# Convolution stage of a two-block network: only the pads of the gated input are cleared, and the output projection waits channel tile by channel tile

## Chip, cores and metric

One core of one Trainium2 chip. The metric is the device time of one execution in microseconds (us); less is better. Engines: TensorE (PE), VectorE (DVE), ScalarE (ACT), GpSimd (POOL), SyncE (SP).

## What is computed

A two-layer block (gated linear attention with retention, then a dense or a mixture-of-experts SwiGLU) is followed by a two-layer block with adaptive norms. In that second block, layer 0 has a gated short convolution as its mixer, and this is the only part that the change touches. It runs on 256 tokens of the sequence and 256 tokens of a context (512 in all, never mixed), with 1024 channels:

```
h_x = h_x + 0.5 * mx[2] * ffn1(pre(h_x, g_norm[0, 0], mx[0], mx[1]))        # "ffn00"
nx  = pre(h_x, g_norm[0, 1], mx[3], mx[4])                                  # norm 6
b_gate, c_gate, u = jnp.split(nx @ w_in, 3, axis=-1)                        # "conv_cu", "conv_b"
ox  = (b_gate * conv3_centred(c_gate * u, conv_w)) @ w_out                  # taps; "conv_out"
h_x = h_x + mx[5] * ox                                                      # the same for the context
h_x = h_x + 0.5 * mx[8] * ffn2(pre(h_x, g_norm[0, 2], mx[6], mx[7]))        # norm 7, "ffn01"
```

`conv3_centred` is a convolution of width 3 along the tokens, channel by channel, with a zero token ahead of the first and behind the last one of each of the two sequences.

## The kernel before

All activations lie channel-major: 8 tiles of 128 channels (`KD = 8`) by 512 tokens (`BOTH`). Every fp32 product is made of three passes (`passes`, L1313): both operands are split into a high part in `fp32r` and the rest, and TensorE computes high x high, low x high and high x low.

**Weights** stream in panels of 8 (or 11) tiles of 128x128. SP loads each panel into one of four slots of `raw` (L380) as soon as the low part of the panel that was there is made. `split_hi` on ScalarE (L422 to L428, an ACTIVATE of 128x1024) makes `whi`, `split_lo` on VectorE (L714 to L721, a TENSOR_TENSOR of 128x1024) makes `wlo`. Both run `AHEAD = 3` panels ahead of TensorE, and each waits until TensorE has used the panel four before (`panel_used`). TensorE waits for `lo_split` ahead of each panel.

**Order of the stage.** Norm 6 (L750, L466) makes the channel tiles of `h_hi` and `h_lo` one after the other. TensorE follows it in `first_tiles` (L1367): four output tiles at once, channel tile `k` by channel tile, two channel tiles to a panel, so that the fourth panel of `conv_cu` is needed at `k = 6`. The fourth panel is the first one whose split comes after norm 6 on ScalarE and VectorE. In between VectorE has one instruction of its own, the fill of the whole buffer `zc` with zeros (L1263). `zc` is 128 x 8 channel tiles x 2 sequences x 258 tokens; the products fill the 256 middle tokens of each (L1269), so that only the first and last token of each sequence have to be zero.

`linear` (L1379) then does the other 12 panels of `conv_cu`, the 8 of `conv_b` and the 8 of `conv_out`, one output tile to a panel: 8 channel tiles x 3 passes = 24 matmuls of 128x512. For `conv_cu`, ScalarE copies one output tile of each pair out of PSUM (L615) and VectorE multiplies it with the other into `zc` (L1269).

**Behind `conv_b`** the engines work by pairs of channel tiles (L1272 to L1289, L616 to L621). Per pair VectorE does two `split_lo`, then for each tile `k` three instructions for the taps (L1279, L1281 twice), a wait until TensorE has finished tile `k` of `conv_b`, and the product with it into `stage_b` (L1284, semaphore `y_ready`). ScalarE does two `split_hi` and for each tile the high part `y_hi` (L621, semaphore `y_hi`). At the end of the pair VectorE subtracts twice for `y_lo` (L1288) and raises `evacuated`. Before `conv_out`, TensorE waits for all four pairs at once (L1598), and then runs `linear("conv_out", ...)` in a loop of two rounds of four panels. `linear_out` (L461 on ScalarE, L808 on VectorE) adds its output to `X`, with the squares of norm 7 beside it.

Queues: `raw` comes through SP's queue, the modulation weights (`ada`) through POOL's; in the convolution stage only SP's is in use.

Of the kernel before, what the change touches and what calls it, by code (L numbers as in the profile page):

```python
# [19 lines left out]
F32 = mybir.dt.float32  # L20
# [3 lines left out]
ALU = mybir.AluOpType  # L24
ACT = mybir.ActivationFunctionType
# [5 lines left out]
KD = D // PART  # L31
SEQ = 256
CTX = 256
BOTH = SEQ + CTX
# [17 lines left out]
USED0 = 1  # L52
AHEAD = 3
# [14 lines left out]
P0, G0 = {}, {}  # L68
# [9 lines left out]
def width(q):  # L78

    return (KD if q in NARROW else PANEL) * PART  # L80
# [84 lines left out]
def build(nc, wstream, adastream, c_rows, vecs, consts, xT, ctxT, pos, w_ga, w_alpha, router, out, last="end"):  # L165
    ctx = ExitStack()
    with ctx:
        def sb(name, shape, dt=F32, stack=ctx):
            return stack.enter_context(nc.sbuf_tensor(name, shape, dt))

        def sem(name):
            return ctx.enter_context(nc.semaphore(name))
# [13 lines left out]
        stage_a = sb("stage_a", [PART, 2, BOTH])  # L186
        stage_b = sb("stage_b", [PART, 2, BOTH])
# [17 lines left out]
        with ExitStack() as s:  # L205
# [5 lines left out]
            with ExitStack() as s2:  # L211
                zc = sb("zc", [PART, KD, 2, SEQ + 2], F32, s2)
                y_hi = sb("y_hi", [PART, KD, BOTH], F32R, s2)
                y_lo = sb("y_lo", [PART, KD, BOTH], F32R, s2)
# [23 lines left out]
        PS = ctx.enter_context(nc.psum_tensor("PS", [PART, 8, 512], F32))  # L238
# [5 lines left out]
        def V(name, i, n=1):  # L244
            return vec[:, VEC[name][0] + i:VEC[name][0] + i + n]
# [44 lines left out]
        hi_split, lo_split = sem("hi_split"), sem("lo_split")  # L290
        panel_used = sem("panel_used")
# [3 lines left out]
        evacuated = sem("evacuated")  # L295
# [11 lines left out]
        def S(name):  # L307
            if name not in named:
                named[name] = sem(name)
            return named[name]  # L310
# [31 lines left out]
        def runs(name):  # L342
            return last == "end" or ORDER.index(name) < ORDER.index(last)
# [69 lines left out]
        def _(act):  # L413
# [8 lines left out]
            def split_hi(q, dp=0, n=None):  # L422

                n = n or width(q)
                act.wait_ge(raw_in[q % SLOTS], 16 * (q // SLOTS + 1) + 16 // SLOTS * dp)
                if q >= SLOTS - 1:
                    act.wait_ge(panel_used, USED0 + q - SLOTS + 1 + dp)
                nc.scalar.activation(whi[:, q % SLOTS, 0:n], raw[:, q % SLOTS, 0:n], ACT.Copy).then_inc(hi_split, 1)  # L428
# [26 lines left out]
            def roots(n):  # L455

                w = NORMS[n][0] // PART
                act.wait_ge(ms_ready, n + 1)
                nc.scalar.activation(root[:, 0:w], ms[:, 0:w], ACT.Sqrt).then_inc(root_ready, 1)
# [145 lines left out]
            if runs("conv_cu"):  # L605
                roots(6)
                modulate(6)
                for f in range(KD):
                    q = P0["conv_cu"] + 2 * f
                    split_hi(q + AHEAD)  # L610
                    split_hi(q + AHEAD + 1)
                    act.wait_ge(panel_used, USED0 + max(q + 2, P0["conv_cu"] + 4))
                    if f >= 2:
                        act.wait_ge(evacuated, G0["conv_cu"] + f - 1)
                    nc.scalar.activation(stage_a[:, f % 2, :], PS[:, 2 * (f % 2), :], ACT.Copy).then_inc(S("conv_c"), 1)  # L615
                for f in range(KD):  # L616
                    split_hi(P0["conv_b"] + f + AHEAD)
                    if f % 2:
                        for k in (f - 1, f):
                            act.wait_ge(S("y_ready"), k + 1)  # L620
                            nc.scalar.activation(y_hi[:, k, :], stage_b[:, k % 2, :], ACT.Copy).then_inc(S("y_hi"), 1)  # L621
                linear_out("conv_out", BOTH)
            if runs("ffn01"):
                roots(7)
# [6 lines left out]
            if runs("mla"):  # L631
                roots(9)
                modulate(9)
                p0, g0 = P0["mla"], G0["mla"]
# [70 lines left out]
        def _(dve):  # L705
            step = [0]

            def link(ins):

                step[0] += 1  # L710
                ins.then_inc(dve_step, 1)
                dve.wait_ge(dve_step, step[0])

            def split_lo(q, dp=0, n=None):  # L714

                n = n or width(q)
                dve.wait_ge(hi_split, q + 1 + dp)
                if q >= SLOTS - 1:
                    dve.wait_ge(panel_used, USED0 + q - SLOTS + 1 + dp)
                nc.vector.tensor_tensor(wlo[:, q % SLOTS, 0:n], raw[:, q % SLOTS, 0:n], whi[:, q % SLOTS, 0:n].bitcast(F32),  # L720
                                        ALU.subtract).then_inc(lo_split, 1)  # L721
# [528 lines left out]
            def gate(l, w):  # L1250
                return lambda t, s: gate2[:, l, w, t, s:s + 1]
# [8 lines left out]
                mods2(0, (1, 2))  # L1260
            if runs("conv_cu"):
                norm(6)
                link(nc.vector.memset(zc[:, :, :, :], 0.0))  # L1263
                for f in range(KD):
                    q = P0["conv_cu"] + 2 * f
                    split_lo(q + AHEAD)
                    split_lo(q + AHEAD + 1)
                    dve.wait_ge(S("conv_c"), f + 1)
                    nc.vector.tensor_tensor(zc[:, f, :, 1:SEQ + 1], stage_a[:, f % 2, :].rearrange("p (s t) -> p s t", s=2),  # L1269
                                            PS[:, 2 * (f % 2) + 1, :].rearrange("p (s t) -> p s t", s=2), ALU.mult).then_inc(evacuated, 1)  # L1270
                dve.wait_ge(evacuated, G0["conv_cu"] + KD)
                for f in range(KD):  # L1272
                    split_lo(P0["conv_b"] + f + AHEAD)
                    if f % 2 == 0:
                        continue
                    for k in (f - 1, f):

                        t = stage_a[:, k % 2, :].rearrange("p (s t) -> p s t", s=2)
                        link(nc.vector.tensor_scalar(t, zc[:, k, :, 0:SEQ], V("conv", k), None, ALU.mult))  # L1279
                        for tap in (1, 2):  # L1280
                            link(nc.vector.scalar_tensor_tensor(out=t, in0=zc[:, k, :, tap:tap + SEQ], scalar=V("conv", KD * tap + k),  # L1281
                                                                in1=t, op0=ALU.mult, op1=ALU.add))
                        dve.wait_ge(panel_used, USED0 + P0["conv_b"] + k + 1)
                        nc.vector.tensor_tensor(stage_b[:, k % 2, :], stage_a[:, k % 2, :], PS[:, 2 * (k // 2 % 2) + k % 2, :],  # L1284
                                                ALU.mult).then_inc(S("y_ready"), 1)
                    for k in (f - 1, f):
                        dve.wait_ge(S("y_hi"), k + 1)
                        ins = nc.vector.tensor_tensor(y_lo[:, k, :], stage_b[:, k % 2, :], y_hi[:, k, :].bitcast(F32), ALU.subtract)  # L1288
                    ins.then_inc(evacuated, 1)  # L1289
                linear_out("conv_out", BOTH, gate(0, 1))  # L1290
            if runs("ffn01"):
                norm(7)
# [17 lines left out]
        def _(pe):  # L1310
            mm = nc.tensor.matmul

            def passes(o, left, right, start, stop):  # L1313

                mm(o, left[0], right[0], start=start, stop=False)  # L1315
                mm(o, left[0], right[1], start=False, stop=False)  # L1316
                return mm(o, left[1], right[0], start=False, stop=stop)  # L1317

            def weights(q, tile):
                w = slice(PART * tile, PART * tile + PART)  # L1320
                return whi[:, q % SLOTS, w], wlo[:, q % SLOTS, w]
# [57 lines left out]
            def linear(name, n, T, src, first=0):  # L1379

                p0, g0 = P0[name], G0[name]
                with nc.tensor.Fori(first // 4, n // 4) as i:
                    for j in range(4):
                        if j % 2 == 0:
                            pe.wait_ge(evacuated, g0 + j // 2 - 1 + 2 * i)
                        pe.wait_ge(lo_split, p0 + j + 1 + 4 * i)
                        for k in range(KD):
                            ins = passes(PS[:, j, 0:T], weights(p0 + j, k), (src[0][:, k, 0:T], src[1][:, k, 0:T]),
                                         k == 0, k == KD - 1)
                        ins.then_inc(panel_used, 1)  # L1390
# [202 lines left out]
            if runs("conv_cu"):  # L1593
                norm(6)
                first_tiles(6, "conv_cu", (h_hi[BOTH], h_lo[BOTH]), (BOTH,) * 4)
                linear("conv_cu", 16, BOTH, (h_hi[BOTH], h_lo[BOTH]), first=4)
                linear("conv_b", 8, BOTH, (h_hi[BOTH], h_lo[BOTH]))
                pe.wait_ge(evacuated, G0["conv_b"] + 4)  # L1598
                linear("conv_out", 8, BOTH, (y_hi, y_lo))
            for n, name in ((7, "ffn01"), (8, "ffn10")):  # L1600
                if runs(name):
                    norm(n)
# [258 lines left out]
```

## Time and profile before

| what | value |
|---|---|
| median of 3 runs | 3238.17 us (3237.45 to 3241.3) |
| the profiled execution's own time | 3237.93 us |
| its span | 3236.3 us |
| mean granted TensorE clock | 0.961 of full speed |
| TensorE matmul busy | 3055.3 us, 94% of the span |
| VectorE busy | 1977.7 us, 61% |
| ScalarE busy | 1238.3 us, 38% |
| DMA | 510.77 MB, mean 158 GB/s |

The span is the time from the first to the last instruction that the profiler saw; the execution's own time is 1.6 us longer. Times inside the trace count from the span's start. The convolution stage lies between about 1835 and 2034 us, about 200 us of the span. The granted clock is given in parts of full speed: 1.00 is 2.4 GHz and 0.50 is 1.2 GHz.

### The profile page before, as it was taken

How to read it: one execution, taken by the hardware profiler on the slowest of the kernel's cores; microseconds unless marked ns; L12 is line 12 of the kernel's file. 1: busy time of each engine (PE TensorE's matmuls, PEld its weight loads, DVE VectorE, ACT ScalarE, POOL GpSimd, SP SyncE). 2: the span in 40 equal slices, each digit the busy share in tenths (PEclk: the TensorE clock that was granted, in tenths of full speed). 3: DMA queues.
4: the chain of work that ended last, by engine and by line, in shares of the span. 5: the costliest groups of instructions: out<-in, count | busy, mean ns of one | idle time of the engine just before them, and what ended most of it. 6: DMA issues, size and time to landing. Idle time of an engine off the chain costs nothing.

```text
span 3236.3 us, 49492 instructions
## 1 busy us (share of the span) xinstructions
PE 3055.3 (94%) x18548; PEld 2681.2 (83%) x18548; DVE 1977.7 (61%) x2667; ACT 1238.3 (38%) x1510; POOL 118.0 (4%) x227
## 2 busy tenths in 40 slices
PE   4889998899999999989999999999999999977999
PEld 3779997689999999988888777888888888763899
DVE  5767767556666666657757525564656646544555
ACT  3425444244444454435232322423224232411544
POOL 0000000000000000000000000000000000000000
PEclk9979999889999999989999999999999999977999
DMA  7646765436666666644545233343434435210355
GB/s 278 235 131 229 266 212 183 134 108 198 200 210 201 201 196 200 198 155 146 176 141 177 86 105 99 106 160 122 162 133 133 159 127 163 72 33 0 124 189 164
DMA packets 118696, 510.77 MB, mean 158 GB/s; under 512 B 12848, under 2 KB 16304, under 8 KB 118336
## 3 DMA queue, kind: packets, MB, share of 16 engines
q1 hardware_dynamic: 83936, 381.99, 35.4%
q0 software_dynamic: 32112, 117.45, 11.2%
q10 hardware_dynamic: 2544, 9.96, 0.8%
q8 instruction: 62, 1.02, 0.1%
q14 instruction: 42, 0.34, 0.0%
HBM read 508.31 MB, written 1.05 MB: 157 GB/s over the span
## 4 chain that ended last, share of the span: by engine, by line
PE 89%; DVE 6%; ACT 3%; issue 1%; DMA 1%; ACTq 0%; DVEq 0%
PE PS L1315 24%; PE PS L1317 24%; PE PS L1316 24%; PE PS L1426 3%; PE PS L1427 3%; PE PS L1430 3%; PE PS L1326 1%; DMA ada_first<-in_adastream 1%; ACT h_hi L476 1%; PE PS L1340 1%; PE PS L1706 1%; DVE wlo L720 1%; ACT whi L428 1%; PE PS L1705 1%; ACT stage_b L476 1%
## 5 line engine op out<-in xcount | busy, mean ns | idle before, releaser
L720 DVE TENSOR_TENSOR wlo<-raw,whi 128x1408 fp32r<-128x1408 f32 (+1 forms) x556 | 844.5, 1541 | 342.5 <-ACT whi L428 341.8
L428 ACT ACTIVATE whi<-raw 128x1408 fp32r<-128x1408 f32 (+1 forms) x556 | 726.4, 1313 | 816.8 <-PE PS L1317 739.8
L1315 PE MATMUL PS<-h_hi,whi 128*128 128x256 f32 (+1 forms) x3200 | 1017.8, 318 | 5.9 <-DVE h_lo L1056 3.2
L1317 PE MATMUL PS<-h_hi,wlo 128*128 128x256 f32 (+1 forms) x3200 | 1017.0, 318 | 0.0
L1316 PE MATMUL PS<-h_lo,whi 128*128 128x256 f32 (+1 forms) x3200 | 1017.0, 318 | 0.0
L1315 PEld LDWEIGHTS PS<-h_hi,whi 128*128 128x128 f32 x3200 | 603.3, 189 | 56.4 <-issue 9.2
L1317 PEld LDWEIGHTS PS<-h_hi,wlo 128*128 128x128 f32 x3200 | 603.3, 189 | 46.8
L1316 PEld LDWEIGHTS PS<-h_lo,whi 128*128 128x128 f32 x3200 | 603.3, 189 | 46.8
L1316 PE MATMUL PS<-hid_lo,whi 128*128 128x256 f32 (+1 forms) x1584 | 505.9, 319 | 0.0
L1315 PE MATMUL PS<-hid_hi,whi 128*128 128x256 f32 (+1 forms) x1584 | 505.9, 319 | 0.0
L1317 PE MATMUL PS<-hid_hi,wlo 128*128 128x256 f32 (+1 forms) x1584 | 505.9, 319 | 0.0
L1317 PEld LDWEIGHTS PS<-hid_hi,wlo 128*128 128x128 f32 x1584 | 298.7, 189 | 24.2
L1315 PEld LDWEIGHTS PS<-hid_hi,whi 128*128 128x128 f32 x1584 | 298.7, 189 | 24.1
L1316 PEld LDWEIGHTS PS<-hid_lo,whi 128*128 128x128 f32 x1584 | 298.7, 189 | 24.1
L850 DVE TENSOR_TENSOR stage_b<-stage_a,PS 128x256 f32<-128x256 f32 (+1 forms) x198 | 100.9, 509 | 343.1 <-ACT stage_a L502 341.0
L741 DVE SCALAR_TENSOR_TENSOR ada<-ada,cond 128x1024 f32<-128x1024 f32 x222 | 271.6, 1223 | 35.5 <-DMA ada<-in_adastream 13.1
L741 DVE SCALAR_TENSOR_TENSOR PS<-ada,cond 128x1024 f32<-128x1024 f32 x144 | 177.0, 1229 | 7.0 <-DVE ada L741 7.0
L1426 PE MATMUL PS<-h_hi,whi 128*128 128x256 f32 (+1 forms) x576 | 171.7, 320 | 3.4 <-DVE gates L1080 1.8
L1427 PE MATMUL PS<-h_hi,wlo 128*128 128x256 f32 (+1 forms) x576 | 171.3, 320 | 0.0
L853 DVE TENSOR_TENSOR hid_lo<-stage_b,hid_hi 128x256 fp32r<-128x256 f32 (+1 forms) x198 | 101.9, 515 | 109.9 <-ACT hid_hi L505 109.9
L505 ACT ACTIVATE hid_hi<-stage_b 128x256 fp32r<-128x256 f32 (+1 forms) x198 | 96.9, 489 | 170.1 <-DVE stage_b L850 170.1
L502 ACT ACTIVATE stage_a<-PS 128x256 f32<-128x256 f32 (+1 forms) x198 | 88.6, 447 | 179.5 <-PE PS L1317 165.1
(299 smaller groups left out, 2641.3 us busy)
## 6 DMA issues: line engine op xcount, KB each, us to landing
raw<-in_wstream SPq DMA_DIRECT2D x436, 704.0 KB, 4.7
ada<-in_adastream POOLq DMA_DIRECT2D x222, 512.0 KB, 4.4
raw<-in_wstream SPq DMA_DIRECT2D x120, 512.0 KB, 3.8
ada_first<-in_adastream ACTq DMA_DIRECT2D x6, 1536.0 KB, 23.1
con<-in_consts SPq DMA_DIRECT2D x1, 1031.5 KB, 18.3
X<-in_xT SPq DMA_DIRECT2D x1, 1024.0 KB, 14.0
X<-in_ctxT SPq DMA_DIRECT2D x1, 1024.0 KB, 5.9
cond<-in_c_rows POOLq DMA_DIRECT2D x1, 1024.0 KB, 7.9
```

Of the source, the lines that this page charges most:

```text
L428: nc.scalar.activation(whi[:, q % SLOTS, 0:n], raw[:, q % SLOTS, 0:n], ACT.Copy).then_inc(hi_split, 1)
L505: nc.scalar.activation(hid_hi[T][:, u, :], stage_b[:, u % 2, 0:T], ACT.Copy).then_inc(hid_hi_done, 1)
L720: nc.vector.tensor_tensor(wlo[:, q % SLOTS, 0:n], raw[:, q % SLOTS, 0:n], whi[:, q % SLOTS, 0:n].bitcast(F32), ALU.subtract).then_inc(lo_s ...
L741: nc.vector.scalar_tensor_tensor(out=waste, in0=weights, scalar=1.0, in1=cond[:, k, :], op0=ALU.mult, op1=ALU.mult, accum_out=col).then_in ...
L850: nc.vector.tensor_tensor(stage_b[:, u % 2, 0:T], stage_a[:, u % 2, 0:T], PS[:, 2 * (u % 3) + 1, 0:T], ALU.mult).then_inc(evacuated, 1)
L853: nc.vector.tensor_tensor(hid_lo[T][:, u, :], stage_b[:, u % 2, 0:T], hid_hi[T][:, u, :].bitcast(F32), ALU.subtract).then_inc(hid_ready, 1)
L1315: mm(o, left[0], right[0], start=start, stop=False)
L1316: mm(o, left[0], right[1], start=False, stop=False)
L1317: return mm(o, left[1], right[0], start=False, stop=stop)
L1426: mm(bank, left[0], right[0], start=k == 0, stop=False)
L1427: mm(bank, left[1], right[0], start=False, stop=False)
L1430: ins = mm(bank, left[0], right[1], start=False, stop=k == KD - 1)
```

## The change

Three edits. (1) VectorE clears only the first and the last token of each sequence in `zc`: two MEMSETs of 128 x 16 elements in place of one of 128 x 4128. (2) Behind `conv_b`, ScalarE and VectorE go tile by tile instead of pair by pair. ScalarE makes `y_hi` of tile `k` right behind each `split_hi`; VectorE does one `split_lo`, the taps of tile `k`, `y_lo` of the tile before, and then the product with `conv_b`. `y_lo` of an even tile raises the new semaphore `y_even`, that of an odd one `evacuated`. (3) TensorE doesn't wait for all of `y` before `conv_out`. The first four panels are written out, and in the first of them it waits ahead of each channel tile for that tile's `y_lo`; the other four stay in the loop.

```diff
--- before.py
+++ after.py
@@ -615,10 +615,8 @@
                     nc.scalar.activation(stage_a[:, f % 2, :], PS[:, 2 * (f % 2), :], ACT.Copy).then_inc(S("conv_c"), 1)
                 for f in range(KD):
                     split_hi(P0["conv_b"] + f + AHEAD)
-                    if f % 2:
-                        for k in (f - 1, f):
-                            act.wait_ge(S("y_ready"), k + 1)
-                            nc.scalar.activation(y_hi[:, k, :], stage_b[:, k % 2, :], ACT.Copy).then_inc(S("y_hi"), 1)
+                    act.wait_ge(S("y_ready"), f + 1)
+                    nc.scalar.activation(y_hi[:, f, :], stage_b[:, f % 2, :], ACT.Copy).then_inc(S("y_hi"), 1)
                 linear_out("conv_out", BOTH)
             if runs("ffn01"):
                 roots(7)
@@ -1260,7 +1258,9 @@
                 mods2(0, (1, 2))
             if runs("conv_cu"):
                 norm(6)
-                link(nc.vector.memset(zc[:, :, :, :], 0.0))
+                for pad in (0, SEQ + 1):
+                    ins = nc.vector.memset(zc[:, :, :, pad:pad + 1], 0.0)
+                link(ins)
                 for f in range(KD):
                     q = P0["conv_cu"] + 2 * f
                     split_lo(q + AHEAD)
@@ -1269,24 +1269,25 @@
                     nc.vector.tensor_tensor(zc[:, f, :, 1:SEQ + 1], stage_a[:, f % 2, :].rearrange("p (s t) -> p s t", s=2),
                                             PS[:, 2 * (f % 2) + 1, :].rearrange("p (s t) -> p s t", s=2), ALU.mult).then_inc(evacuated, 1)
                 dve.wait_ge(evacuated, G0["conv_cu"] + KD)
-                for f in range(KD):
-                    split_lo(P0["conv_b"] + f + AHEAD)
-                    if f % 2 == 0:
-                        continue
-                    for k in (f - 1, f):
-
-                        t = stage_a[:, k % 2, :].rearrange("p (s t) -> p s t", s=2)
-                        link(nc.vector.tensor_scalar(t, zc[:, k, :, 0:SEQ], V("conv", k), None, ALU.mult))
-                        for tap in (1, 2):
-                            link(nc.vector.scalar_tensor_tensor(out=t, in0=zc[:, k, :, tap:tap + SEQ], scalar=V("conv", KD * tap + k),
-                                                                in1=t, op0=ALU.mult, op1=ALU.add))
-                        dve.wait_ge(panel_used, USED0 + P0["conv_b"] + k + 1)
-                        nc.vector.tensor_tensor(stage_b[:, k % 2, :], stage_a[:, k % 2, :], PS[:, 2 * (k // 2 % 2) + k % 2, :],
-                                                ALU.mult).then_inc(S("y_ready"), 1)
-                    for k in (f - 1, f):
-                        dve.wait_ge(S("y_hi"), k + 1)
-                        ins = nc.vector.tensor_tensor(y_lo[:, k, :], stage_b[:, k % 2, :], y_hi[:, k, :].bitcast(F32), ALU.subtract)
-                    ins.then_inc(evacuated, 1)
+
+                def y_low(k):
+                    dve.wait_ge(S("y_hi"), k + 1)
+                    nc.vector.tensor_tensor(y_lo[:, k, :], stage_b[:, k % 2, :], y_hi[:, k, :].bitcast(F32),
+                                            ALU.subtract).then_inc(evacuated if k % 2 else S("y_even"), 1)
+
+                for k in range(KD):
+                    split_lo(P0["conv_b"] + k + AHEAD)
+                    t = stage_a[:, k % 2, :].rearrange("p (s t) -> p s t", s=2)
+                    link(nc.vector.tensor_scalar(t, zc[:, k, :, 0:SEQ], V("conv", k), None, ALU.mult))
+                    for tap in (1, 2):
+                        link(nc.vector.scalar_tensor_tensor(out=t, in0=zc[:, k, :, tap:tap + SEQ], scalar=V("conv", KD * tap + k),
+                                                            in1=t, op0=ALU.mult, op1=ALU.add))
+                    if k:
+                        y_low(k - 1)
+                    dve.wait_ge(panel_used, USED0 + P0["conv_b"] + k + 1)
+                    nc.vector.tensor_tensor(stage_b[:, k % 2, :], stage_a[:, k % 2, :], PS[:, 2 * (k // 2 % 2) + k % 2, :],
+                                            ALU.mult).then_inc(S("y_ready"), 1)
+                y_low(KD - 1)
                 linear_out("conv_out", BOTH, gate(0, 1))
             if runs("ffn01"):
                 norm(7)
@@ -1595,8 +1596,20 @@
                 first_tiles(6, "conv_cu", (h_hi[BOTH], h_lo[BOTH]), (BOTH,) * 4)
                 linear("conv_cu", 16, BOTH, (h_hi[BOTH], h_lo[BOTH]), first=4)
                 linear("conv_b", 8, BOTH, (h_hi[BOTH], h_lo[BOTH]))
-                pe.wait_ge(evacuated, G0["conv_b"] + 4)
-                linear("conv_out", 8, BOTH, (y_hi, y_lo))
+                p0 = P0["conv_out"]
+                for j in range(4):
+                    if j % 2 == 0:
+                        pe.wait_ge(evacuated, G0["conv_out"] + j // 2 - 1)
+                    pe.wait_ge(lo_split, p0 + j + 1)
+                    for k in range(KD):
+                        if j == 0:
+                            if k % 2:
+                                pe.wait_ge(evacuated, G0["conv_b"] + k // 2 + 1)
+                            else:
+                                pe.wait_ge(S("y_even"), k // 2 + 1)
+                        ins = passes(PS[:, j, :], weights(p0 + j, k), (y_hi[:, k, :], y_lo[:, k, :]), k == 0, k == KD - 1)
+                    ins.then_inc(panel_used, 1)
+                linear("conv_out", 8, BOTH, (y_hi, y_lo), first=4)
             for n, name in ((7, "ffn01"), (8, "ffn10")):
                 if runs(name):
                     norm(n)
```

## Rows read from the trace of the kernel before

**Rows 1.** Page, part 1: busy time, share and instructions by engine.
```profile
PE 3055.3 (94%) x18548; PEld 2681.2 (83%) x18548; DVE 1977.7 (61%) x2667; ACT 1238.3 (38%) x1510; POOL 118.0 (4%) x227
```

**Rows 2.** Waits in 1835 to 2045 us: us in total, times, longest.
```profile
PE PS L1315 <- DVE y_lo L1288: 3.9, 1, 3.9
PE PS L1360 <- DVE wlo L720: 3.9, 1, 3.9
```

**Rows 3.** Timeline, first pause: start us, us, engine, line, what, [idle before <-releaser].
```profile
1852.20 2.00 ACT L428 ACTIVATE whi<-raw 128x1024 fp32r<-128x1024 f32 x2
...
1852.34 0.69 DVE L775 TENSOR_TENSOR h_lo<-stage_b,h_hi 128x512 fp32r<-128x512 f32 x1 [1.28 <-ACT stage_b L476]
...
1853.65 1.10 PE L1364 MATMUL PS<-h_lo,whi 128*128 128x512 f32 x4
1853.84 3.50 DVE L1263 MEMSET zc<- 128x4128 f32 x1 [0.81 <-ACT whi L428]
1857.37 2.36 DVE L720 TENSOR_TENSOR wlo<-raw,whi 128x1024 fp32r<-128x1024 f32 x2
...
1858.65 0.79 PE L1360 MATMUL PS<-h_hi,whi 128*128 128x512 f32 x1 [3.90 <-DVE wlo L720]
...
1865.05 0.39 PE L1361 MATMUL PS<-h_hi,wlo 128*128 128x512 f32 x1
...
1868.81 0.50 PE L1315 MATMUL PS<-h_hi,whi 128*128 128x512 f32 x1 [1.49 <-DVE zc L1269]
...
1869.15 0.39 PE L1316 MATMUL PS<-h_lo,whi 128*128 128x512 f32 x1
```

**Rows 4.** VectorE groups by form, the fills: busy us, mean ns, idle before.
```profile
L1263 DVE MEMSET zc<- 128x4128 f32 x1 | 3.5, 3498 | 0.8 <-ACT whi L428 0.8
...
L984 DVE MEMSET mix<- 128x1536 f32 x2 | 2.7, 1338 | 0.5 <-issue 0.5
```

**Rows 5.** Windows: us, busy by engine, PEclk, DMA share, GB/s.
```profile
1865.00:1881.00 16.00, 14.51 (x62) 11.38 (x62) 6.02 (x7) 5.63 (x8) 0.00 (x0) 1.00 0.42 133
1858.60:1865.00 6.40, 6.35 (x15) 5.00 (x16) 1.14 (x1) 0.00 (x0) 0.00 (x0) 0.51 0.54 164
1985.40:1991.20 5.80, 5.74 (x14) 4.56 (x15) 1.17 (x1) 0.00 (x0) 0.00 (x0) 0.51 0.32 90
```

**Rows 6.** Timeline, TensorE, second pause.
```profile
1981.13 0.40 PE L1317 MATMUL PS<-h_hi,wlo 128*128 128x512 f32 x1
1985.46 0.79 PE L1315 MATMUL PS<-y_hi,whi 128*128 128x512 f32 x1 [3.93 <-DVE y_lo L1288]
...
1991.16 0.40 PE L1316 MATMUL PS<-y_lo,whi 128*128 128x512 f32 x1
```

**Rows 7.** Timeline, VectorE, the stage behind `conv_b`.
```profile
1938.21 1.23 DVE L720 TENSOR_TENSOR wlo<-raw,whi 128x1024 fp32r<-128x1024 f32 x1 [0.31 <-ACT whi L428]
1943.35 1.22 DVE L720 TENSOR_TENSOR wlo<-raw,whi 128x1024 fp32r<-128x1024 f32 x1 [3.91 <-ACT whi L428]
...
1946.59 0.69 DVE L1284 TENSOR_TENSOR stage_b<-stage_a,PS 128x512 f32<-128x512 f32 x1
1947.19 0.48 DVE L1279 TENSOR_SCALAR stage_a<-zc,vec 128x512 f32<-128x512 f32 x1
```

**Rows 8.** Timeline, ScalarE, the same stage.
```profile
1942.26 1.06 ACT L428 ACTIVATE whi<-raw 128x1024 fp32r<-128x1024 f32 x1 [4.13 <-PE PS L1317]
1947.31 0.64 ACT L621 ACTIVATE y_hi<-stage_b 128x512 fp32r<-128x512 f32 x1 [3.99 <-DVE stage_b L1284]
1950.00 0.63 ACT L621 ACTIVATE y_hi<-stage_b 128x512 fp32r<-128x512 f32 x1 [2.06 <-DVE stage_b L1284]
1950.54 1.05 ACT L428 ACTIVATE whi<-raw 128x1024 fp32r<-128x1024 f32 x1
```

**Rows 9.** Chain that ended last, second pause: start us, us, what.
```profile
1983.74 0.64 ACT y_hi L621
1984.40 0.70 DVE y_lo L1288
```

## Prediction

> **What bounds the kernel now.** I began with the page: TensorE is busy for 94% of the span, VectorE for 61%, ScalarE for 38% [rows 1]. So an edit pays where TensorE stands still, and hardly anywhere else. The second view is the list of waits over the convolution stage. TensorE stands still twice there for 3.9 us: once for `wlo` in `first_tiles`, once for `y_lo` ahead of `conv_out` [rows 2]. These are the two places the diff touches. The third view is the timeline around each.
>
> *First pause.* TensorE starts the last four matmuls of channel tile 5 at 1853.65 and the next at 1858.65 [rows 3]. At full clock a matmul of 512 columns follows the last after 0.234 us (14.51 us busy with 62 matmuls in the window at clock 1.00 [rows 5]), so it was due at 1853.65 + 4 x 0.234 = 1854.59. Lost: 4.06 us. The fourth panel's `wlo` is late because VectorE starts it at 1857.37, behind the fill of `zc`, while ScalarE's `whi` for it (the first of the two in the 2.00 us from 1852.20) was there near 1853.26 (one takes 1.06 [rows 3, 8]). The pause has a second price. The granted clock is 0.51 in the window after it [rows 5], that is 1.2 GHz, and 15 matmuls take from 1858.65 to 1865.05, 6.40 us where 15 x 0.234 = 3.51 would do. Lost: another 2.89 us. Together **6.95 us**.
>
> *Second pause.* `conv_b` ends with a matmul at 1981.13, the next was due at 1981.36, and came at 1985.46: 4.10 us. Again the clock is at 0.51 after it [rows 5]; 13 matmuls take from 1985.46 to 1991.16 [rows 6], 5.70 us for 3.04. Lost: 2.66 us. Together **6.76 us**. What TensorE waited for is the tail of the last pair: taps, product, `y_hi`, `y_lo`.
>
> **The change, part by part.**
>
> *(1) The fill.* It shows 3.50 us with 0.81 us of idle time ahead of it [rows 3]. Is that idle time part of it? The group of the smaller fills says yes: 2 x 1536 elements in 2.7 + 0.5 us is 1.04 ns an element, and 3.50 + 0.81 over 4128 elements is 1.04 as well, while without the idle time the two are 0.87 and 0.85 [rows 4]. VectorE was free at 1852.34 + 0.69 = 1853.03, and 1853.03 + 4.31 is just where `wlo` starts. Neither reading is proved, as ScalarE's `whi` is named as releaser. By my reading the two small fills (2 x 16 elements, 0.1 to 0.2 us with their link) end near 1853.2, ahead of `whi`. `wlo` then starts at 1853.30, ends near 1854.53, and the pause is gone. If instead the 0.81 us stay, `wlo` starts at about 1854.0 and TensorE pauses for some 0.7 us. I take 0, the end of the range that the two fills' rows agree on, and keep 0.7.
>
> The Trainium skill has a rule for this (VectorE: DVE Perf Modes, section "Zero memsets can be issued as uint32 (trn2)"): a memset takes one cycle per element whatever the type. By it, at that page's 0.96 GHz, 4128 elements take an estimated 4.3 us: the 3.50 us with the 0.81 ahead of them, and the sum is the one above; by the row's 3.50 us alone the gain would be 0.7 us less.
>
> What is late next in `first_tiles`? `h_lo` of the last tile was ready at 1853.03 and the fifth panel's `wlo` would follow at about 1855.7; TensorE needs them after 1857. The wait for the first product into `zc` (idle until 1868.81 [rows 3]) hangs on TensorE itself and moves along unchanged. SP issues its reloads when `wlo` is made; that is now 4 us earlier, while TensorE wants them 7 us earlier, and they were already there long before use. No new DMA is added. Gain of part 1: **6.95 us**.
>
> *(2) Tile by tile behind `conv_b`.* No instruction is added, but the order makes one closed chain. Product `k` on VectorE releases `y_hi` `k` on ScalarE, and queued behind that is `split_hi` for the next panel; VectorE's `split_lo` waits for it, and behind that are the taps of tile `k + 1`, `y_lo` of tile `k` and product `k + 1`. Its length, from starts to starts: product to `y_hi` 1946.59 to 1947.31 = 0.72; `y_hi` to the next `split_hi` 1950.00 to 1950.54 = 0.54; that to `split_lo` 1942.26 to 1943.35 = 1.09; `split_lo` and taps to the product 1943.35 to 1946.59 = 3.24; `y_lo`, priced as the like-sized product, 1946.59 to 1947.19 = 0.60 [rows 7, 8]. Sum **6.19 us**. TensorE makes a tile in 24 x 0.234 = 5.62. So the chain slips 0.57 us a tile.
>
> Product 0 can start when TensorE is done with tile 0, at 1942.26 (ScalarE's release [rows 8]); its taps, behind the `split_lo` of 1938.21, are ready at 1941.45. Product 7 then starts at 1942.26 + 7 x 6.19 = 1985.59. The slip doesn't stop TensorE inside `conv_b`: PSUM of tile 4 is wanted at 1942.26 + 3 x 5.62 = 1959.1 and is freed by `y_lo` 1, at 1942.26 + 2 x 6.19 + 0.1 = 1954.7, and panels are split more than 5 us ahead.
>
> *(3) Waits of `conv_out` tile by tile.* TensorE goes on at 1981.36 if `y_lo` 5 is there: 1942.26 + 6 x 6.19 - 0.60 + 0.70 = 1979.5, so it is. Channel tile `k` is due at 1981.36 + k x 0.703. Tile 6 is due at 1985.58 and `y_lo` 6 ends at 1985.59 - 0.60 + 0.70 = 1985.69: 0.1 us. Tile 7 is due at 1986.28; `y_lo` 7 starts 0.72 + 0.66 (`y_hi` to `y_lo`, 1983.74 to 1984.40 [rows 9]) behind product 7 and ends 0.70 later, at 1987.67. With 0.1 us to TensorE (0.05 behind `wlo` in the first pause, 0.36 behind `y_lo` in the second) it starts at about 1987.77: a pause of **1.50 us**, and 0.11 for a slow first matmul (1868.81 to 1869.15 is 0.34 [rows 3]). Does it cost clock? The nearest row is the idle 1.49 us ahead of 1868.81, and the window around it shows 1.00 [rows 3, 5]; so I take nothing. Bounds: nothing, and the 2.66 us of the second pause. Gain of parts 2 and 3: 6.76 - 1.61 = **5.15 us**. Writing out four panels adds no matmul, and `first_tiles`, written out too, keeps its 0.234 us.
>
> **Sum.** 6.95 + 5.15 = 12.1 us off the profiled execution's 3237.93 gives 3225.8. The median of the runs lies 0.24 above it, so I say **3226.1 us**. Behind the stage everything hangs on TensorE and moves along.
>
> **Rivals.**
>
> *A, the short pause drops the clock.* For: both long pauses did it. Against: a pause of the same size didn't. Price 2.66: gain 9.4, **3228.7 us**. The Trainium skill knows such a mechanism (TensorE: Matmul & The Clock Gate, section "A second HAM failure mode: psum-queue depth-cycling"): frequent small idle times between groups of matmuls make the clock swing. That speaks against waiting tile by tile, and by it the time would be this rival's; so far the trace, with 1.00 around its short pause, doesn't bear it out.
>
> *B, the chain is longer than its rows.* 0.3 us more a tile is 2.1 us at product 7: a pause of 3.6 us, near enough to 3.9 to pay the 2.66 too. Gain 12.1 - 2.1 - 2.7 = 7.3, **3230.9 us**; without the clock, 3228.2.
>
> *C, the chain keeps pace* (the slip isn't there, for instance since waits overlap better than the sums say). No pause in `conv_out`: gain 13.7, **3224.5 us**.
>
> *D, given back later.* The kernel's mean clock is 0.96, so there are other stretches at 1.2 GHz. Shifted by 12 us they can turn out longer or appear anew; two new ones (2.9 + 2.7) leave 6.5: about **3231.7 us**, the edge of no change.
>
> *E, slower.* Place: the first panels of `conv_out`. If the waits keep the clock at 1.2 GHz, each matmul costs 0.427 - 0.234 = 0.193 us more (0.427 from the 6.40 us for 15). It decides from 12.1 / 0.193 = 63 matmuls, 2.6 panels. All eight would cost 192 x 0.193 = 37 us: **3263 us**. Against it: waits stand only in the first panel, 24 matmuls, and the clock came back after 15 and 13.
>
> **How the numbers follow.** A measurement of this kernel can tell about 0.2% (6.5 us) from no change, so 3231.7 is the bound. Forecast 0.55, A 0.17, B 0.10, C 0.07, D 0.08, E 0.03. Faster: the forecast, A, B and C, 0.89, less 0.01 for a B beyond its price: 0.88. Same: D and that: 0.09. Slower: E, 0.03. The range goes from C with 1 us for the runs' spread, 3223.3, to 3231.3 on the side of B: the forecast with its 0.7 and A lie inside; most of D and E are left out.
>
> **What would show it.** The fill's row is replaced by two short ones, `wlo` starts at 1853.3, no idle time on TensorE ahead of L1360 and clock 1.00 through 1855 to 1866: part 1. Products behind `conv_b` 6.2 us apart against 5.62 for TensorE: the chain. One idle of about 1.5 us ahead of the eighth channel tile of `conv_out`, clock 1.00: part 3. A product spacing of 5.6, a `wlo` at 1854 or a clock near 0.5 in `conv_out` would each prove a step wrong.

## Result, and the profile after

Over 12 runs of each, side by side, the changed kernel takes 3232.53 us (median, 3226.72 to 3247.45) and the kernel before 3241.45 (3235.14 to 3247.16). The ratio is 0.9974, 95% interval 0.9962 to 0.9987: faster by 4.2 to 12.3 us. The predicted time was 3226.1 us, the range ended at 3231.3. The 12.1 us forecast lie inside the interval of the ratio, at its far end; the time itself lies outside the range.

The stage did what was forecast. First the timeline of the changed kernel where the first pause was (start us, us, engine, line, what, idle before):

```profile
1857.79 0.69 DVE L773 TENSOR_TENSOR h_lo<-stage_b,h_hi 128x512 fp32r<-128x512 f32 x1 [1.28 <-ACT stage_b L476]
1858.44 0.10 DVE L1262 MEMSET zc<- 128x16 f32 x2
1858.79 2.36 DVE L718 TENSOR_TENSOR wlo<-raw,whi 128x1024 fp32r<-128x1024 f32 x2 [0.25 <-DVE zc L1262]
```
```profile
1859.10 1.10 PE L1365 MATMUL PS<-h_lo,whi 128*128 128x512 f32 x4
1860.07 0.50 PE L1361 MATMUL PS<-h_hi,whi 128*128 128x512 f32 x1
...
1867.44 0.50 PE L1316 MATMUL PS<-h_hi,whi 128*128 128x512 f32 x1 [1.49 <-DVE zc L1269]
```

The two fills take 0.10 us, `wlo` starts 1.00 us behind the start of the last `h_lo`, and TensorE goes on 0.97 us after the start of its last four matmuls (four of them take 0.94); in the kernel before it was 5.00 us [rows 3]. The wait for the first product into `zc` is again 1.49 us. Then the timeline of TensorE where the second pause was, and the windows over both places and over a third one that is told below:

```profile
1979.76 0.39 PE L1318 MATMUL PS<-h_hi,wlo 128*128 128x512 f32 x1
1979.99 0.39 PE L1316 MATMUL PS<-y_hi,whi 128*128 128x512 f32 x1
...
1984.23 0.50 PE L1316 MATMUL PS<-y_hi,whi 128*128 128x512 f32 x1
...
1984.80 0.40 PE L1318 MATMUL PS<-y_hi,wlo 128*128 128x512 f32 x1
1986.21 0.50 PE L1316 MATMUL PS<-y_hi,whi 128*128 128x512 f32 x1 [1.01 <-DVE y_lo L1275]
```
```profile
1858.00:1867.40 9.40, 7.95 (x34) 5.89 (x32) 3.60 (x6) 3.06 (x4) 0.00 (x0) 1.00 0.36 112
1980.00:1990.00 10.00, 8.99 (x38) 6.76 (x37) 7.96 (x11) 2.86 (x4) 0.00 (x0) 1.00 0.27 79
2791.50:2798.40 6.90, 6.90 (x41) 6.90 (x41) 1.19 (x4) 0.95 (x2) 0.00 (x0) 0.62 0.01 2
```

`conv_out` follows `conv_b` without a gap (1979.76 to 1979.99), tile 6 is 0.05 us late, tile 7 is due at 1984.80 + 0.23 = 1985.03 and comes at 1986.21. The clock is 1.00 in both windows; in the kernel before it was 0.51 after either pause [rows 5].

From the last `h_lo` of norm 6 (the last row of L773, L775 before) to the first sum of norm 7 the kernel before takes 1852.34 [rows 3] to 2033.36 = 181.02 us, the changed one 1857.79 to 2026.65 = 168.86: **12.16 us less**. This length is called the stage from here on. The two spans differ by only 3.4 us. The rest of the difference lies outside the stage: 5.45 us more ahead of it, where nothing was changed, and 3.31 us more behind it. The experiments are about these.

### The profile page after: what moved, and what is told of

Read it like the earlier page. It is cut to its first block, busy times and chain, and to the rows that moved or that the text cites. A ratio compares the mean times of both kernels' runs of the same rounds, so it can differ in the third digit from the quotient of the medians.

```text
span 3232.9 us, 49483 instructions
## 1 busy us (share of the span) xinstructions
PE 3057.3 (95%) x18548; PEld 2683.0 (83%) x18548; DVE 1973.5 (61%) x2668; ACT 1237.7 (38%) x1510; POOL 118.0 (4%) x227
## 4 chain that ended last, share of the span: by engine, by line
PE 89%; DVE 6%; ACT 3%; issue 1%; ACTq 0%; DVEq 0%
PE PS L1316 23%; PE PS L1318 23%; PE PS L1317 23%; PE PS L1427 3%; PE PS L1428 3%; PE PS L1431 3%; PE PS L1327 1%; DVE wlo L718 1%; ACT whi L428 1%; PE PS L1341 1%; PE PS L1719 1%; DVE ada_first L739 1%; PE PS L1718 1%; PE PS L1536 1%; PE PS L1544 1%
## 5 line engine op out<-in xcount | busy, mean ns | idle before, releaser
L739 DVE SCALAR_TENSOR_TENSOR ada<-ada,cond 128x1024 f32<-128x1024 f32 x222 | 271.5, 1223 | 36.2 <-DMA ada<-in_adastream 13.7
```

Of the source, the lines that this page charges most:

```text
L739: nc.vector.scalar_tensor_tensor(out=waste, in0=weights, scalar=1.0, in1=cond[:, k, :], op0=ALU.mult, op1=ALU.mult, accum_out=col).then_in ...
```

## Experiments

All runs of the kernel before of these comparisons together (102) have a mean of 3240.1 us and lie between 3228 and 3253. So a single time says little here; I give means over 9 to 12 runs (5 and 6 in one case) with 95% intervals, and beside them places in the traces.

**1. The two kernels again, and the two parts by themselves.**

The kernel before, unchanged:

> The kernel before, unchanged, against itself: what a comparison tells from nothing. Theory 1 (the convolution stage gained 12.2 us as forecast, and the rest of the span wanders by some us from execution to execution by where the low-clock stretches fall): ratio 1.000 with an interval that holds 1; from the square root of norm 6 to that of norm 7 this trace shows 206.2 us again, within 1 us, while the parts ahead of it and behind it differ from the first trace of the kernel before by 1 to 5 us each. Rival (the change itself makes later stages slower): the parts ahead and behind agree with the first trace of the kernel before within 1 us.

The change, unchanged:

> The change, unchanged, on another chip run. Theory 1: ratio near 0.9963 (12.1 of 3241 us), the interval holds it; the part from norm 6 to norm 7 is about 195 us as in the first trace of the change, and the part behind norm 7 wanders to both sides of that of the kernel before (1196.0 us). Rival (given back later): the ratio stays near 0.9974 or nearer 1, and the part behind norm 7 is again some 3 us longer than the 1196 us of the kernel before.

The two fills alone:

> The kernel before with the two small fills alone. Prediction's part 1: no idle time on TensorE at the fourth panel, no low clock after it, 6.95 us less: ratio 0.9979. Rival (the fill was hidden or only half the pause): under 4 us, ratio over 0.9988. The second pause stays at 4.1 us with its low clock.

```diff
-                link(nc.vector.memset(zc[:, :, :, :], 0.0))
+                for pad in (0, SEQ + 1):
+                    ins = nc.vector.memset(zc[:, :, :, pad:pad + 1], 0.0)
+                link(ins)
```

The change with the whole fill put back (the same three lines the other way round in the changed kernel):

> The change with the whole fill put back. Parts 2 and 3 alone: 5.15 us less, ratio 0.9984, and the trace shows the 3.9 us pause with its low clock at the fill and the short pause of 1.3 to 1.6 us ahead of the eighth channel tile of the output projection. With the other run of one part, the two gains add up to that of the whole change; if a part hangs on the other, they do not.

| kernel | ratio, 95% interval | mean less the side-by-side mean of before, us | last `h_lo` to first sum of norm 7, us |
|---|---|---|---|
| before, again | 0.9993 (0.9977 to 1.0009) | -1.2 ± 3.4 | 180.33 |
| two fills alone | 0.9992 (0.9976 to 1.0007) | -4.8 ± 4.4 | 173.02 |
| whole fill, tile by tile | 0.9991 (0.9976 to 1.0005) | -3.4 ± 3.6 | 174.42 |
| change, again | 0.9993 (0.9975 to 1.0010) | -4.1 ± 4.4 | 168.85 |

By the length of the stage the parts don't add up. With 180.3 as the mean of three traces in which both pauses stand (181.02, 180.33, and 179.53 of the kernel `written_out` below), part 1 alone gives 7.3 and parts 2 and 3 alone give 5.9, together 13.2, but both at once give 11.4. The two places taken separately show why:

| trace | last `h_lo` to the matmul behind the wait for `zc`, us | low clock there, us | last matmul of `conv_b` to first sum of norm 7, us | low clock there, us |
|---|---|---|---|---|
| before, two traces | 16.47, 16.04 | 6.8, 6.8 | 52.23, 51.97 | 6.8, 6.8 |
| `written_out` (below) | 15.21 | 3.4 | 52.00 | 6.8 |
| two fills alone | 9.66 | none | 51.04 | 3.4 |
| whole fill, tile by tile | 15.22 | 3.4 | 46.87 | none |
| change, two traces | 9.65, 9.66 | none | 46.89, 46.88 | none |

Between the two places every one of these traces has the same 112.3 us. Each part acts in its own place alone: the fills bring the first to 9.66 with or without the rest, the other two parts bring the second to 46.9. What wanders is the price of a pause that stays: the stretch at clock 0.50 behind it is 6.8 us long in one trace and 3.4 in another, and in both kernels with one part alone it happened to be the short one. So the fills are worth 5.6 to 6.8 us and parts 2 and 3 are worth 4.2 to 5.3, by how the clock falls. The change's stage lasted 168.86 and 168.85 us in two traces; no low clock falls in it. The list of waits of TensorE in the trace with only the two fills shows the second pause alone:

```profile
PE PS L1317 <- DVE y_lo L1290: 3.9, 1, 3.9
PE PS L1317 <- DVE zc L1271: 1.5, 1, 1.5
```

and that with the whole fill and the tiles one by one shows the first with the short one:

```profile
PE PS L1359 <- DVE wlo L718: 3.9, 1, 3.9
PE PS L1314 <- DVE zc L1267: 1.5, 1, 1.5
PE PS L1314 <- DVE y_lo L1273: 1.0, 1, 1.0
```

The whole times can't separate the parts. But they were lower than hoped: the two sets of runs of the change (24) have a mean of 3234.2, 5.9 ± 2.8 us under the kernel before, half of 12.1. My expectation for `after_again`, a ratio near 0.9963 inside the interval, failed; its ratio of 0.9993 is even that of the unchanged kernel against itself. The rival written down with it held: from the first sum of norm 7 to the end of the span the change took 1206.25 and 1206.11 us in its two traces, the kernel before 1202.94 and 1202.74. This part did not wander from trace to trace, as I had expected of `before_again`.

**2. Ended behind the stage, and the chain broken.**

> The kernel before, ended behind the convolution stage (it leaves out the two feed-forward stages, the attention and the last feed-forward stage that follow; its time is read against the next kernel's alone). Its span should be near 2040 us, the place of norm 7 in the traces of the whole kernel, plus the output transfer.

> The change, ended at the same place (the same parts are left out). Theory 1 (what is missing from the forecast 12.1 us was given back behind the stage, in low-clock stretches of norms 8 to 10 that fall otherwise): its mean is 11 to 13 us below that of the kernel before ended there. Rival (the stage, or the part ahead of it, gave less): the difference is 4 to 8 us, like that of the whole kernels (5.2 us over 24 and 59 runs).

```diff
-LAST = "end"
+LAST = "ffn01"
```

Means: 2045.5 (6 runs, 2041.5 to 2053.4) against 2031.8 (5 runs, 2031.1 to 2032.9): 13.7 us, ± 3.5 by the spread of the runs, and nearer 4.5 as they are so few. Some of it is chance ahead of the stage: in the two traces the last `h_lo` of norm 6 comes at 1865.6 and 1854.9 us. But up to the end of the stage the gain is there in full, and the rival of 4 to 8 us fell. What was missing went missing behind it.

> The change with the taps of tile k ahead of split_lo on VectorE, so that split_hi on ScalarE runs beside them. By the chain's rows VectorE needs 0.60 + 2.09 + 1.15 + 0.60 = 4.4 us a tile, under TensorE's 5.62: products 5.62 us apart instead of 6.17, no pause ahead of the eighth channel tile of the output projection, and norm 6 to norm 7 some 1.5 us shorter than the change's 194 to 195.5. If the chain isn't what holds product 7 back, the pause of 1.0 to 1.5 us stays. In the whole time 1.5 us can't be told.

```diff
                 for k in range(KD):
-                    split_lo(P0["conv_b"] + k + AHEAD)
                     t = stage_a[:, k % 2, :].rearrange("p (s t) -> p s t", s=2)
                     ...
+                    split_lo(P0["conv_b"] + k + AHEAD)
                     if k:
                         y_low(k - 1)
```

Ratio 0.9977 (0.9965 to 0.9989), 8.0 ± 3.3 us less. The products behind `conv_b` in its VectorE timeline:

```profile
1964.16 0.69 DVE L1288 TENSOR_TENSOR stage_b<-stage_a,PS 128x512 f32<-128x512 f32 x1 [1.10 <-PE PS L1318]
...
1969.78 0.69 DVE L1288 TENSOR_TENSOR stage_b<-stage_a,PS 128x512 f32<-128x512 f32 x1 [1.10 <-PE PS L1318]
...
1975.41 0.69 DVE L1288 TENSOR_TENSOR stage_b<-stage_a,PS 128x512 f32<-128x512 f32 x1 [1.11 <-PE PS L1318]
```

In the changed kernel's VectorE timeline the last two were:

```profile
1977.92 0.68 DVE L1288 TENSOR_TENSOR stage_b<-stage_a,PS 128x512 f32<-128x512 f32 x1
...
1984.09 0.68 DVE L1288 TENSOR_TENSOR stage_b<-stage_a,PS 128x512 f32<-128x512 f32 x1
```

6.17 us apart with no idle time that names TensorE, against 5.62 or 5.63 now, each waiting 1.1 us for TensorE. The pause ahead of tile 7 is gone and the stage is 167.46 us long, 1.40 less. The chain was the cause of the short pause.

**3. Where the rest went.** I compared the traces behind the stage, place by place. One place differs between kernels and not between runs of one kernel: norm 9, ahead of the attention, some 760 us behind the end of the stage. TensorE's timeline in the changed kernel:

```profile
2788.97 0.39 PE L1318 MATMUL PS<-hid_hi,wlo 128*128 128x512 f32 x1
2789.21 0.28 PE L1341 MATMUL PS<-con,stage_b 128*128 128x1 f32 x2
2791.01 0.38 PE L1341 MATMUL PS<-con,stage_b 128*128 128x1 f32 x2 [1.53 <-issue]
2791.26 0.36 PE L1341 MATMUL PS<-con,stage_a 128*128 128x1 f32 x2
```

and in the kernel before:

```profile
2795.68 0.39 PE L1317 MATMUL PS<-hid_hi,wlo 128*128 128x512 f32 x1
2795.91 0.50 PE L1340 MATMUL PS<-con,stage_b 128*128 128x1 f32 x4
2796.27 0.36 PE L1340 MATMUL PS<-con,stage_a 128*128 128x1 f32 x2
```

After two of the 24 small matmuls that the profile counts there (128x1), TensorE stands still for 1.53 us, and no engine is named: "issue" is time in which it waited for nothing that the profile shows. In the list of TensorE's waits over the whole kernel it is the only one put down to issue; the kernel before has none. The granted clock is 0.62 in the window from 2791.50 (above). In the kernel before it is 1.00 until the sums are done and falls only behind them:

```profile
2796.00:2800.00 4.00, 4.00 (x38) 4.00 (x37) 1.63 (x8) 1.91 (x2) 0.00 (x0) 1.00 0.00 0
2800.00:2804.00 4.00, 4.00 (x16) 3.02 (x17) 1.26 (x4) 0.20 (x1) 0.00 (x0) 0.57 0.00 0
```

ScalarE's table load and square root show the price:

```profile
2790.97 1.28 ACT L459 ACT_TABLE_LOAD   x1
2796.80 0.20 ACT L459 ACTIVATE root<-ms 128x4 f32<-128x4 f32 x1 [4.55 <-DVE ms L754]
```

5.83 us apart. In the kernel before:

```profile
2797.67 1.28 ACT L459 ACT_TABLE_LOAD   x1
2800.28 0.20 ACT L459 ACTIVATE root<-ms 128x4 f32<-128x4 f32 x1 [1.33 <-DVE ms L756]
```

2.61 us apart: **3.2 us** given back, nearly all of the 3.31. The four traces so far with four panels of `conv_out` written out (of three kernels) all have the idle time (1.51 to 1.79 us), the three without (of two kernels) don't. So I formed a second theory: it is the place in TensorE's instruction stream that matters, not the waits or the times. Three kernels test it.

> The change with conv_out kept in its loop of two rounds; the waits per channel tile stand in the loop body. Theory 2 (the four panels written out put 96 more matmuls into TensorE's instruction stream, and this moves an instruction fetch of 1.5 us into norm 9, where TensorE then also falls to the low clock): no idle time put down to issue among the sums of norm 9, norm 9's root within 2.6 us of its table load as in the kernel before (5.2 to 7.5 us in the four kernels with the panels written out), and the whole 12 us gain shows: mean near 3227, ratio 0.9963. Rival 1 (the missing part is chance of the clock): the idle time may go, but the ratio stays near 0.9984 (5.1 us). Rival 2 (the 1.5 us come from something else in the change): they stay.

```diff
-                for j in range(4):
-                    if j % 2 == 0:
-                        pe.wait_ge(evacuated, G0["conv_out"] + j // 2 - 1)
-                    pe.wait_ge(lo_split, p0 + j + 1)
-                    ...
-                linear("conv_out", 8, BOTH, (y_hi, y_lo), first=4)
+                with nc.tensor.Fori(0, 2) as i:
+                    for j in range(4):
+                        if j % 2 == 0:
+                            pe.wait_ge(evacuated, G0["conv_out"] + j // 2 - 1 + 2 * i)
+                        pe.wait_ge(lo_split, p0 + j + 1 + 4 * i)
+                        ...
```

(the waits for each channel tile and the passes stand unchanged in the body).

> Both amendments: conv_out in its loop, and the taps ahead of split_lo. Theory 2: 12.2 + 1.5 = 13.7 us below the kernel before, mean near 3225.6, ratio 0.9958; no pause ahead of the eighth tile and none put down to issue in norm 9. Under rival 1 no better than the change with the taps ahead alone (8.3 us).

(Both edits shown above.)

> The kernel before, with nothing but the first four panels of conv_out written out ahead of a loop of one round; all its waits as they were. Theory 2: 1.5 us of idle time put down to issue among the sums of norm 9, some 3 us between the table load and the root there more than the 2.6 of before, and a mean 3 to 7 us above the kernel before: ratio 1.001 to 1.002. Rival 1: nothing of this, ratio 1.000.

```diff
                 pe.wait_ge(evacuated, G0["conv_b"] + 4)
-                linear("conv_out", 8, BOTH, (y_hi, y_lo))
+                p0 = P0["conv_out"]
+                for j in range(4):
+                    if j % 2 == 0:
+                        pe.wait_ge(evacuated, G0["conv_out"] + j // 2 - 1)
+                    pe.wait_ge(lo_split, p0 + j + 1)
+                    for k in range(KD):
+                        ins = passes(PS[:, j, :], weights(p0 + j, k), (y_hi[:, k, :], y_lo[:, k, :]), k == 0, k == KD - 1)
+                    ins.then_inc(panel_used, 1)
+                linear("conv_out", 8, BOTH, (y_hi, y_lo), first=4)
```

| kernel | panels of `conv_out` | idle put down to issue in norm 9, us | table load to root, us | stage, us | first sum of norm 7 to the end, us | ratio, 95% interval | mean less before, us |
|---|---|---|---|---|---|---|---|
| before, two traces | loop | none | 2.61, 2.62 | 181.02, 180.33 | 1202.94, 1202.74 | | |
| two fills alone | loop | none | 2.62 | 173.02 | 1201.63 | 0.9992 | -4.8 ± 4.4 |
| `in_loop` | loop | none | 2.62 | 168.87 | 1205.58 | 0.9971 (0.9957 to 0.9985) | -11.5 ± 3.5 |
| `loop_taps_first` | loop | none | 2.62 | 167.44 | 1201.97 | 0.9954 (0.9936 to 0.9972) | -16.2 ± 3.0 |
| `written_out` | written out | 1.51 | 5.51 | 179.53 | 1208.55 | 1.0004 (0.9990 to 1.0018) | +0.5 ± 3.3 |
| change, two traces | written out | 1.53, 1.79 | 5.83, 5.17 | 168.86, 168.85 | 1206.25, 1206.11 | 0.9974, 0.9993 | -7.9 ± 3.8, -4.1 ± 4.4 |
| whole fill, tile by tile | written out | 1.51 | 7.49 | 174.42 | 1210.40 | 0.9991 | -3.4 ± 3.6 |
| `taps_first` | written out | 1.52 | 5.69 | 167.46 | 1206.36 | 0.9977 | -8.0 ± 3.3 |

The kernel `written_out` has the old waits and the old fill, and its TensorE timeline has the idle time:

```profile
2801.20 0.28 PE L1340 MATMUL PS<-con,stage_b 128*128 128x1 f32 x2
2802.99 0.38 PE L1340 MATMUL PS<-con,stage_b 128*128 128x1 f32 x2 [1.51 <-issue]
```

`in_loop`, with the new waits in a loop, does not, and its stage is as short as the change's. In all ten traces of whole kernels the idle time goes with the code's form, and `written_out` has it though nothing else in it differs from the kernel before. So the cause of the pause in norm 9 is the written-out code. Between table load and root it is worth 2.6 to 4.9 us (5.17 to 7.49 against 2.61). The whole part behind the stage says the same: 1201.6 to 1205.6 us in the five traces with the loop, 1206.1 to 1210.4 in the five written out, 4.6 us between the means. `in_loop`, at 1205.58, shows that this part also wanders by some 3 us without the pause.

The whole times are weaker. The mean of `in_loop` is 11.5 us below the kernel before, against 7.9 and 4.1 for the change, but the 0.9984 of rival 1 is still just inside the interval of its ratio; it is outside that of `loop_taps_first`. The runs of `written_out` (+0.5 ± 3.3, expected 3 to 7) don't decide between theory 2 and no cost at all.

The version with both amendments, `loop_taps_first`, is faster than both kernels: 3227.35 us median in 9 runs against 3241.82 of the kernel before beside it, 14.5 us or 0.46%.

## Why the prediction was right or wrong

- **First pause, 6.95 us: right.** The reading that the 0.81 us of idle time belong to the fill held: `wlo` came 1.00 us behind the start of the last `h_lo` (0.96 forecast, some 1.7 by the other reading), and TensorE had no idle time left. At its place the part gave 6.8 us in the two first traces; against the other traces in which the pause stands it is 5.6 to 6.4.
- **Chain of 6.19 us a tile: right.** It measured 6.17. Product 7 started 1984.09 - 1940.90 = 43.2 us after product 0, forecast 43.3.
- **Short pause, 1.50 us: right in kind, a little smaller.** Tile 7 came 1.18 us late (1.01 shown idle) and tile 6 0.05. So parts 2 and 3 gave slightly more than 5.15, 5.3 us, in the same two traces. Rival B fell. Rival C wasn't the case here, but is what the amended order makes of it: 1.4 us.
- **The sum of both, 12.1 us: 12.16 in these two traces, by some luck.** The kernel before had the long low-clock stretch behind both its pauses in the trace that the prediction priced. Over three traces with both pauses the stage gives 11.4. The prediction took the low clock of one trace as fixed and gave its price no range.
- **No clock lost at the short pause: right.** The window around it shows 1.00, so rivals A and E fell. The rule of the Trainium skill named with A (TensorE: Matmul & The Clock Gate, "A second HAM failure mode: psum-queue depth-cycling") speaks of frequent idle times; the trace, with 1.00 around one idle of 1.01 us among 24 matmuls, shows no swing of the clock.
- **"Writing out four panels adds no matmul": the step that failed.** It is true of the matmuls that TensorE executes, and the prediction put the cost of writing them out at nothing on that ground. But the panels are 96 more matmuls in TensorE's code, and with them 1.5 us of idle time appeared in norm 9, with a longer low-clock stretch: 3.2 us given back there in the first two traces, 4.6 between the means behind the stage. With it rival D, given back later, was half right: the place was behind the stage and partly a matter of the clock, but it came from a pause that the change itself made, not from a shift by 12 us.
- **"Behind the stage everything hangs on TensorE and moves along": wrong for the same reason.** The traces show no second place that goes with the kernel.
- **The level.** I took 3238.2 from three runs. Over 102 the mean is 3240.1, and in the comparison's 12 the median 3241.45. Of the 6.4 us between 3226.1 and 3232.5, 3.2 are norm 9 and 3.3 is the level: 3241.45 - 12.1 + 3.2 = 3232.6. That the time fell out of the range is due to these two together. That they fit to 0.1 us is luck, with medians of 12 runs that wander by some us. The range had 1 us for the spread, where the kernel before goes from 3228 to 3253.

## What to carry to other kernels

Don't put the price of written-out code at nothing because no instruction is executed more: look in the trace far behind the edit, at short bursts of small instructions, for idle time put down to issue, and try the same waits inside the loop (a wait on a constant that is already met costs nothing that shows in the second round: 168.87 us for the stage, against 168.86). Where each tile passes through two engines in turn, add up the whole ring, also the queued work that isn't part of the tile; here, moving one `split_lo` behind the taps took the ring from 6.17 to under 5.62 us. And where single runs spread over 25 us, compare the length of a stage between two instructions: it repeated to 0.02 us where no low clock fell in it, and to 1.5 us where two pauses had their low clock, while 12 runs gave ± 4. Place by place it says more than in one piece.

## What was not expected of the hardware

The time of one unchanged kernel wanders far more than three runs show: the last `h_lo` of norm 6 came between 1846.6 and 1859.5 us in ten traces, though all code up to there does the same. It came later in the five traces with the written-out code (1853.0 to 1859.5) than in the five with the loop (1846.6 to 1852.4), but the kernel before ended behind the stage, a loop, had it at 1865.6, so I take this for chance. The same pause costs more or less low clock from run to run: the stretch at 0.50 was 6.8 us long behind some and 3.4 behind others (table above). That their places explain the whole spread was not tested.

The idle time in norm 9 is read as an instruction fetch, and this is an inference. What speaks for it: no engine or semaphore is named, it comes and goes with the code's form, and the instruction queue moved one packet between 2786.0 and 2789.2 us, just ahead of it. Against it, the kernel before has one there too (2792.0 to 2795.9), without a pause, and the changed kernel has another behind its pause, between 2791.0 and 2793.5. The Trainium skill (Runtime: NRT & Kernel Launch, section "Instruction fetch mechanics") says that instructions stream in blocks and that crossing to the next is mostly hidden; by that the pause would be an exception of 1.5 us; no run here shows whether it lies at such a crossing. Which instruction lies at the block's edge was not looked at, and another length of written-out code wasn't tried. The runs of the change (5.9 ± 2.8 us less over both sets) are not met by 12.1 - 3.2 = 8.9, which lies just outside their interval. With the means over the traces, 11.4 gained in the stage and 4.6 given back behind it, 6.8 us are left, and these lie inside.
